# Up projection of a fused two-block kernel: two slots' products interleaved matmul by matmul

### Which function is being tuned?

```python
def _conv_ffn(x, norm_ffn_g, w_up, conv_ffn_w, w_down):
    h = _rmsnorm(x, norm_ffn_g)                      # (1, 512, 1024)
    u = _causal_dwconv(h @ w_up, conv_ffn_w)         # w_up (1024, 5632), 3 taps
    gt, up = jnp.split(u, 2, axis=-1)
    return (jax.nn.silu(gt) * up) @ w_down           # w_down (2816, 1024)
```

### What does the change do?

A new function `turns` takes two slots at a time, block by block and pass by pass, and each matmul is followed by the same pass of the other slot in the other bank; the passes come in the order high weight by high input, low weight by high input, high weight by low input. It waits for the weights and the banks of both slots before its first matmul. It replaces `product` in rounds 31 to 40.

```diff
+            def turns(m, s, moving):
+
+                for i in range(2):
+                    pe.wait_ge(weight_low, 4 * m + (s + i + 1))
+                    at_least(pe, taken[s + i], uses(m, s + i))
+                for k in range(KT):
+                    for w, v in ((w_high, 0), (w_low, 0), (w_high, 1)):
+                        for i in range(2):
+                            mm = pe.matmul(acc[:, s + i, :], w[:, s + i, k * P:(k + 1) * P], moving[v][:, k, :],
+                                           start=k == 0 and w is w_high and v == 0, stop=k == KT - 1 and v == 1)
+                            if k == KT - 1 and v == 1:
+                                mm.then_inc(unit_done, 1)
...
             with pe.Fori(R_UP + 1, R_DOWN) as m:
-                for s in range(SLOTS):
-                    product(m, s, h)
+                for s in (0, 2):
+                    turns(m, s, h)
```

### What did one profiled run look like?

One profiled execution on the slowest core, in us unless ns is written; L12 is line 12 of the kernel. 1 busy time (PEld: TensorE's weight loads), 2 busy tenths in 40 slices (PEclk: granted clock), 3 DMA queues, 4 the chain that ended last, 5 costly groups with the idle time before them and its releaser, 6 DMA issues.

```text
span 1245.4 us, 16229 instructions
## 1 busy us (share of the span) xinstructions
PE 1216.8 (98%) x5820; PEld 1010.5 (81%) x5820; DVE 834.8 (67%) x1271; ACT 490.8 (39%) x769; POOL 19.5 (2%) x22
## 2 busy tenths in 40 slices
PE   6899999999999999999999999999999999999996
PEld 6888888888888888888888888888888888877775
DVE  6648988877789987553457866666644444477774
ACT  6453333233243323552234533434433333165641
POOL 3100000000000000000000000000000000000000
PEclk9999999999999999999999999999999999999998
DMA  7433222222123232243322232322243534311111
GB/s 276 150 128 102 101 84 84 87 83 85 68 85 102 88 115 85 85 169 102 101 86 84 102 101 101 101 90 95 87 135 102 203 102 152 102 52 51 36 50 67
DMA packets 34258, 127.02 MB, mean 102 GB/s; under 512 B 3824, under 2 KB 4112, under 8 KB 33696
## 3 DMA queue, kind: packets, MB, share of 16 engines
q1 hardware_dynamic: 32832, 118.50, 28.1%
q0 software_dynamic: 944, 7.44, 1.7%
q10 hardware_dynamic: 432, 0.40, 0.1%
HBM read 124.20 MB, written 5.27 MB: 104 GB/s over the span
## 4 chain that ended last, share of the span: by engine, by line
PE 95%; DVE 2%; ACT 1%; POOL 1%; DMA 1%; issue 0%; SPq 0%; DVEq 0%; ACTq 0%; POOLq 0%
PE acc L745 81%; PE acc L762 6%; PE acc L779 2%; PE acc L988 1%; PE side L959 1%; PE acc L972 1%; PE side L838 1%; PE side L858 1%; POOL part L388 1%; DVE w_low L1032 1%; DMA mem_in<-mem 1%; PE side L800 0%; PE side L791 0%; DVE result L1545 0%; PE side L848 0%
## 5 line engine op out<-in xcount | busy, mean ns | idle before, releaser
L745 PE MATMUL acc<-h_high,w_high 128*128 128x512 f32 x880 | 342.8, 390 | 0.0
L745 PE MATMUL acc<-h_low,w_high 128*128 128x512 f32 x880 | 342.4, 389 | 0.0
L745 PE MATMUL acc<-h_high,w_low 128*128 128x512 f32 x880 | 342.4, 389 | 0.0
L1032 DVE TENSOR_TENSOR w_low<-w_raw,w_high 128x1024 fp32r<-128x1024 f32 x216 | 264.7, 1234 | 40.0 <-ACT w_high L422 36.5
L422 ACT ACTIVATE w_high<-w_raw 128x1024 fp32r<-128x1024 f32 x216 | 224.5, 1051 | 92.9 <-PE acc L745 89.0
L745 PEld LDWEIGHTS acc<-h_high,w_low 128*128 128x128 f32 x880 | 165.2, 188 | 34.4
L745 PEld LDWEIGHTS acc<-h_high,w_high 128*128 128x128 f32 x880 | 165.2, 188 | 34.1
L745 PEld LDWEIGHTS acc<-h_low,w_high 128*128 128x128 f32 x880 | 165.3, 188 | 33.8
L1100 DVE SCALAR_TENSOR_TENSOR convs<-long_u,par,convs 128x510 f32<-128x510 f32 (+28 forms) x232 | 170.3, 734 | 6.6
L745 PE MATMUL acc<-f_high,w_high 128*128 128x512 f32 x176 | 68.6, 390 | 0.0
L745 PE MATMUL acc<-f_low,w_high 128*128 128x512 f32 x176 | 68.5, 389 | 0.0
(11 more groups left out here) (285 smaller groups left out, 1809.9 us busy)
## 6 DMA issues: line engine op xcount, KB each, us to landing
w_raw<-weights SPq DMA_DIRECT2D x216, 512.0 KB, 3.2
rows_dram<-strip_dram POOLq DMA_DIRECT2D x1, 3072.0 KB, 14.4
x_in<-x SPq DMA_DIRECT2D x2, 1024.0 KB, 12.2
x<-x POOLq DMA_DIRECT2D x1, 2048.0 KB, 8.8
bias<-rows_dram POOLq DMA_DIRECT2D x1, 2048.0 KB, 10.4
out<-result SPq DMA_DIRECT2D x8, 256.0 KB, 2.1
mem_in<-mem SPq DMA_DIRECT2D x2, 512.0 KB, 7.3
par<-params ACTq DMA_DIRECT2D x1, 258.0 KB, 4.4
```

What stands on the lines that cost most here:

```text
L745: mm = pe.matmul(acc[:, bank, 0:width], w[:, s, (skip + b) * P:(skip + b + 1) * P], moving[v][:, k, :], start=first and b == 0 and w is w_ ...
L1032: dve.tensor_tensor(w_low[:, s, :], raw[s][:, :], w_high[:, s, :].bitcast(F32), ALU.subtract)\
```

### How fast was the old version?

| | |
|---|---|
| time, median of 3 runs | 1247.23 us (1246.58 to 1248.08) |
| profiled execution, its span | 1247.16 us, 1245.4 us |
| TensorE matmuls | 1216.8 us busy, 98% of the span, 5820 instructions |
| TensorE weight loads | 1010.5 us, 5820 instructions |
| VectorE, ScalarE | 834.8 us (67%), 490.8 us (39%) |
| chain that ended last | TensorE 95%, of it line 745 (`product`) 81%, line 762 (`two`) 6% |

### Did it help?

New time over old: 1.086, so slower.

The changed kernel took 1355.28 us (1349.61 to 1358.14, 4 runs) against 1247.32 us of the kernel before: 108 us longer, a ratio of 1.086, interval 1.0824 to 1.0896. The profiled execution took 1349.61 us; its span is 1347.8 us, 102.4 us more than the 1245.4 us of before.

What follows compares the result with a forecast made beforehand. TensorE was taken as the bound, so nothing gives the stops back: 1247 us before, plus 19 stops x 4.2 = 80 us, to 1327, plus a few for the clock. Predicted 1329 us, 1316 to 1352.

Steps and rivals of the forecast that it cites:

- The stops: Up projection, pair hand-overs: TensorE waits for both slots' low parts, about 4.2 us at each of 19, 80 us in all.
- No gain from alternating banks: Up projection matmuls: bank changes cost nothing and bring nothing, with steps of 0.2268 us alternating against 0.2267 in one bank.
- the open chain of one product's end: From a product's last matmul start at 758.29, through ScalarE's read, to the weights' low part finished at 762.60: 4.31 us.
- The 0.3 us put in for the restart: At each hand-over, an estimated 0.3 us to wake TensorE and load weights, included in the 4.2 us.
- The rival: The other engines have the second slot rounded before the pair ends, so time stays at 1247 us; chance of same 0.03.
- The clock: TensorE's clock may fall after stops: 1.7 us lost each, 33 us more after all 19, to 1359; only a few counted.

### Why the direction was right and the size was wrong

The forecast was 1329 us, within 1316 to 1352; 1355.3 us were measured, 3 us above the range. The main cause of the 108 us is the hand-over of work in pairs. Both products of a pair now end together, and TensorE needs both slots of the next pair before its first matmul, while ScalarE and VectorE, whose order was left alone, prepare the second of these slots (its high and low part) only behind their first work on the even result. With that preparation moved ahead, and the interleaving kept, the kernel took 1251.2 us against 1355.3: 104 of the 108 us were gone. The stops themselves cost 76 us of the 108, and the clock that fell behind most of them 32.

- **No gain from alternating banks: right.** It was argued from the opening round, where the bank changes at every third matmul and the step is the same as within one bank. With the interleaving kept and the hand-over mended, 92 steps took 20.86 us, 0.2267 each, the same as the 0.2267 of the kernel before. Four us remained, where the first two pairs still wait (3.2 us idle). Handing over in pairs without interleaving, in the old order of matmuls, lost as much and more: 1367.4 us.
- **The stops: right, 19 of them.** The forecast was that TensorE would stand still at the end of a pair until the second slot's low part is ready. The stops were sized from the open chain of one product's end, at 4.2 us each, 80 us in all. The trace has 19 waits for the low part, 69.2 us idle; the distance between pairs whose clock did not fall is 14.9 us instead of 10.9, so 4.0 to 4.1 for most stops. With the stops filled by other matmuls, and their 3.2 us where there is no stop taken off, 76 us remain. This includes 1.5 us ahead of the first pair that the forecast did not have: that pair waits for both banks, the second of which VectorE frees late. The 0.3 us put in for the restart stood on no row. At the stop that ends at 718.73 us TensorE started 0.05 us behind the low part, and its first two matmuls took 0.12 us more than two usual steps. The rival, that the second slot would be ready before the pair ends, did not come: ScalarE and VectorE work in program order, and ahead of this stop they stood waiting 8.90 and 8.36 us for the pair's end.
- **The clock: the step that failed.** The prediction priced a fall of TensorE's clock behind a stop, at 1.7 us a stop and 33 us for all 19, and then counted only "a few", 2 us in the sum, without a reason. It cost 32 us: with 14 matmuls put into each stop the granted clock stayed at 1.00, and 1326.4 us were measured, of which 3.2 us are the set that fills no stop. In the profiled execution of the change, the fastest of its runs, the clock fell behind 14 of the 19 stops, to 0.50 (half of full speed) in the window behind one of them. These falls cost 1349.6 - 1323.2 = 26 us, about 1.9 us each. So the price of one fall was about right, and what was wrong is how many to expect. That 33 and 32 us agree so closely is in part luck: in the profiled execution not every stop was hit, and each hit cost a little more than its price. Without the falls the kernel would have taken about 1323 us, 6 us less than the forecast, which had the stops a little too long.

The trace of before spoke for counting the falls. The row that priced the clock, a granted clock of 0.57 from 36 to 40 us, does not follow a stop of that length: the wait ahead of it was 2.29 us, then came eight matmuls of one column (start us, duration us, instruction, count, and the wait in brackets).

```profile
34.51 1.05 PE L791 MATMUL side<-ones_sb,part 128*128 128x1 f32 x8 [2.29 <-POOL part L388]
```

The stops of the forecast were to be longer, 4.2 us each, and nothing in that trace said that they would be spared. Taking all 19 would have given 1359 us, 4 us from the median. Why some stops were spared stays open.

- **The spread of the runs** comes from the same term. The change took 1349.6 to 1358.1 us with mean clocks of 0.973 to 0.963, in that order: the lower the clock, the longer the time. With the stops filled, four runs lay within 0.6 us.

The Trainium skill, "TensorE: Matmul & The Clock Gate", section "HAM oscillation — how this bites in real kernels", describes bursts of matmuls with waits between them, where the clock falls in every wait and each burst starts at half of it. This case agrees in kind, with 0.50 behind a stop and 1.00 where the stop was filled, and shows that not every stop of this length has to be hit: 14 of 19 in one profile, 19 of 19 in the kernel that handed over pairs without interleaving, where the stops were some 0.2 us longer.

### What carries over to other kernels?

When the granularity at which one engine takes work changes, follow the program order of the engines that feed it: work for the next item that stands behind a wait for this item is hidden only as long as the items end one after the other. Read the gain of a new order from a place where the trace already has it, here the stage with a bank change at every third matmul. And when a change makes TensorE rest again and again, price the fall of the clock for every rest and put that into the middle of the forecast, not into its edge.

### What did the runs show of the hardware?

At full clock the matmuls of 128x512 start every 0.2267 us here, whether neighbours write one bank or two. More surprising was the clock: 14 matmuls whose results nobody reads, put into each rest of about 4 us, made the kernel 28.9 us faster, by 32 us at the stops less 3.2 us of their own where there was no stop. A rest of 3.3 to 3.8 us cost the clock in some places and not in others. Two stops had the same 3.75 us of idle time: behind the one that ended at 766.65 us the matmuls came 0.43 us apart (two from 767.67 to 768.53), behind the one that ended at 831.79 us 18 of them started in 4 us, at a clock of 1.00.
